# Gate, up and input-projection units with their products ordered by chunk and kind over three token blocks

## The edit

Within a unit the loops are turned: chunk, then kind of product, then token block. Three neighbouring matmuls have one weight and write to three banks. The gate and up units change from the third unit of each feed-forward stage on, the units of the input projection from the fifth on; in the latter the one wait for the evacuation stands ahead of the unit. In the third unit of a feed-forward stage, which follows a unit that is evacuated block by block, the three waits for the blocks stand before the first three products.

```diff
     def pe_unit(self, pe, n, after_chunk):
         self.units.ready(pe, n)
+        if n >= 4:
+            pe.wait_ge(self.unit_out, n + 3)
+            for c in range(KC):
+                slot, w = self.units.SPLIT[n % 4], slice(c * P, (c + 1) * P)
+                for k, (wt, xt) in enumerate(((self.units.hi, self.hand.u_hi), (self.units.hi, self.hand.u_lo),
+                                              (self.units.lo, self.hand.u_hi))):
+                    for b in range(NTB):
+                        mm = pe.matmul(self.ps[n % 2][:, b, 0:TB], wt[:, slot, w], xt[:, c, token_block(b)],
+                                       start=c == 0 and k == 0, stop=c == KC - 1 and k == 2)
+            mm.then_inc(self.units.used, 1)
+            return
         for b in range(NTB):
             pe.wait_ge(self.unit_out, 2 * b + n - 1 if n < 4 else n + 3)
             for c in range(KC):
...
                 first = s == 0 and u == 2
                 if not first:
                     wait(pe, up_out if u % 2 else gate_out, s * 2 + u // 2)
-                for b in range(NTB):
-                    if first:
-                        pe.wait_ge(gate_out if b == NTB - 1 else gate_block, 1 if b == NTB - 1 else b + 1)
-                    for c in range(KC):
-                        w = slice(c * P, (c + 1) * P)
-                        t = slice(b * TB, (b + 1) * TB)
-                        mm = mm3(pe, ps[:, b, 0:TB], w_hi[:, u % 3, w], w_lo[:, u % 3, w],
-                                 u_hi[:, c, t], u_lo[:, c, t], c == 0, c == KC - 1)
+                for c in range(KC):
+                    w = slice(c * P, (c + 1) * P)
+                    for n, (wt, xt) in enumerate(((w_hi, u_hi), (w_hi, u_lo), (w_lo, u_hi))):
+                        for b in range(NTB):
+                            if first and c == 0 and n == 0:
+                                pe.wait_ge(gate_out if b == NTB - 1 else gate_block, 1 if b == NTB - 1 else b + 1)
+                            mm = pe.matmul(ps[:, b, 0:TB], wt[:, u % 3, w], xt[:, c, token_block(b)],
+                                           start=c == 0 and n == 0, stop=c == KC - 1 and n == 2)
                 mm.then_inc(up_done, 1)
```

## What the kernel has to compute

```
f = swiglu(rmsnorm(h, ffn1_pre_g), ffn1_wg, ffn1_wu, ffn1_wd)   # width 2816
h = h + 0.5 * rmsnorm(f, ffn1_post_g)
u = rmsnorm(h, mix_pre_g)
c_q, c_kv, k_pe, rw, gates = split(u @ w_in)                    # 36 units of 128 columns
...                                                             # attention, RWKV, merge
f = swiglu(rmsnorm(h, ffn2_pre_g), ffn2_wg, ffn2_wu, ffn2_wd)
h = h + 0.5 * rmsnorm(f, ffn2_post_g)
...                                                             # per-layer embedding
```

## The kernel as it stood

| | |
|---|---|
| median of 3 runs | 3631.59 us (3630.19 to 3632.75) |
| profiled execution, its own time | 3632.45 us |
| profiled execution, span | 3630.7 us |
| mean granted TensorE clock | 0.959 |
| TensorE matmul busy | 3371.2 us (93%), 28,797 matmuls |
| TensorE weight load busy | 3031.0 us (83%), 28,797 loads |
| VectorE busy | 1678.8 us (46%) |
| ScalarE busy | 949.7 us (26%) |

### Its profile

One profiled execution on the slowest core, in us unless ns is written; L12 is line 12 of the kernel. 1 busy time (PEld: TensorE's weight loads), 2 busy tenths in 40 slices (PEclk: granted clock), 3 DMA queues, 4 the chain that ended last, 5 costly groups with the idle time before them and its releaser, 6 DMA issues. The chain is left out here.

```text
span 3630.7 us, 68886 instructions
## 1 busy us (share of the span) xinstructions
PE 3371.2 (93%) x28797; PEld 3031.0 (83%) x28797; DVE 1678.8 (46%) x3133; ACT 949.7 (26%) x1711; POOL 417.4 (11%) x474
## 2 busy tenths in 40 slices
PE   8999999999999799989998788879979999999886
PEld 7999999989999636766665677669969999999876
DVE  3344444363222144434445777755163453453554
ACT  3111111141000113544443343433231111111231
POOL 0000000011000002013332343420110000000112
PEclk9999999999999898999998899989989999999988
DMA  2111011133222203027553111013031111111132
GB/s 109 36 53 53 35 53 53 41 103 116 95 95 89 106 14 120 10 85 229 198 187 130 20 27 27 9 47 123 25 142 47 53 41 47 53 41 53 47 118 103
DMA packets 120260, 275.32 MB, mean 76 GB/s; under 512 B 45860, under 2 KB 61540, under 8 KB 119300
## 3 DMA queue, kind: packets, MB, share of 16 engines
q1 hardware_dynamic: 101540, 195.55, 15.7%
q0 software_dynamic: 18432, 75.51, 5.9%
HBM read 229.25 MB, written 41.63 MB: 75 GB/s over the span
## 5 line engine op out<-in xcount | busy, mean ns | idle before, releaser
L79 PE MATMUL f_psg<-f_u_hi,f_w_hi 128*128 128x352 f32 x1488 | 487.2, 327 | 32.8 <-DVE f_u_lo L359 23.2
L79 PE MATMUL f_psu<-f_u_hi,f_w_hi 128*128 128x352 f32 x1488 | 482.2, 324 | 0.0
L81 PE MATMUL f_psg<-f_u_hi,f_w_lo 128*128 128x352 f32 x1488 | 480.3, 323 | 0.0
L80 PE MATMUL f_psg<-f_u_lo,f_w_hi 128*128 128x352 f32 x1488 | 480.2, 323 | 0.0
L80 PE MATMUL f_psu<-f_u_lo,f_w_hi 128*128 128x352 f32 x1488 | 479.0, 322 | 0.0
L81 PE MATMUL f_psu<-f_u_hi,f_w_lo 128*128 128x352 f32 x1488 | 478.5, 322 | 0.0
L79 PE MATMUL f_psd<-f_hid_hi,f_w_hi 128*128 128x352 f32 x1056 | 343.5, 325 | 3.7 <-DVE f_w_lo L767 3.0
L751 ACT ACTIVATE f_w_hi<-f_raw 128x1024 fp32r<-128x1024 f32 x130 | 135.1, 1054 | 800.3 <-PE f_psg L81 295.7
L80 PE MATMUL f_psd<-f_hid_lo,f_w_hi 128*128 128x352 f32 x1056 | 340.3, 322 | 0.0
L81 PE MATMUL f_psd<-f_hid_hi,f_w_lo 128*128 128x352 f32 x1056 | 340.1, 322 | 0.0
L79 PEld LDWEIGHTS f_psg<-f_u_hi,f_w_hi 128*128 128x128 f32 x1488 | 281.4, 189 | 49.3 <-DVE f_u_lo L359 29.8
(11 more groups left out here) (438 smaller groups left out, 5991.4 us busy)
## 6 DMA issues: line engine op xcount, KB each, us to landing
f_raw<-in_ffn_gu SPq DMA_DIRECT2D x88, 512.0 KB, 4.2
f_raw<-in_ffn_d SPq DMA_DIRECT2D x44, 512.0 KB, 3.7
proj<-c_x SPq DMA_DIRECT2D x36, 528.0 KB, 2.7
f_raw<-in_w_in_units SPq DMA_DIRECT2D x36, 512.0 KB, 3.5
c_x<-proj SPq DMA_DIRECT2D x16, 528.0 KB, 4.1
h<-c_x SPq DMA_DIRECT2D x16, 528.0 KB, 2.9
mgw_raw<-in_merge_units SPq DMA_DIRECT2D x16, 512.0 KB, 4.7
plw_raw<-in_ple_units SPq DMA_DIRECT2D x8, 640.0 KB, 3.9
```

The costliest lines, as they stand in the source:

```text
L79: pe.matmul(out, w_hi, x_hi, start=start, stop=False)
L80: pe.matmul(out, w_hi, x_lo, start=False, stop=False)
L81: return pe.matmul(out, w_lo, x_hi, start=False, stop=stop)
```

## On the chip

New time over old: 1.0068, so slower.

| | before | after |
|---|---|---|
| median of 3 runs | 3631.59 us | 3657.06 us (3652.34 to 3659.89) |
| ratio, 95% interval | | 1.0068 [1.0051, 1.0085] |
| profiled execution: its own time, span | 3632.45, 3630.7 us | 3659.89, 3658.1 us |
| mean granted clock | 0.959 | 0.960 |
| TensorE matmul busy, count | 3371.2 us, 28,797 | 3396.4 us, 28,797 |

What follows compares the result with a forecast made beforehand. The prediction took TensorE to set the pace, with no idle time where the change acts. The reordering at about zero and 1.6 us of waits on 3631.6 gave about 3633 us, 8 in 10 between 3622 and 3650.

Steps and rivals of the forecast that it cites:

- a third product in a row with one weight: In the reordered units: a repeated weight costs what a new one costs, so a third in a row should gain nothing.
- the change of bank after each product: In the 116 reordered units: changing bank after each product instead of after 24, put at about zero.
- the sum's claim: Whole kernel: 3631.6 us before plus 1.6 us for two waits, about 3633 us, with nothing for the reordering itself.
- the rotation: In the 116 reordered units: three products with one weight side by side, bank changed after each, put at about zero.
- products of the feed-forward's down projection: Down products, bank change after six: 93 take 14.83 us, 159.5 ns each, 0.4 ns more than within a unit.
- The strongest way to the other side: Every reordered product pays 2.7 ns for its bank change: 8,352 products, 22 us slower, 3655 us; slower overall 0.18.
- The wait of the third unit in each feed-forward stage: The third unit may go on only when all three banks are evacuated: some 0.8 us twice, 1.6 us.

## Afterwards

### Why the prediction was wrong

The forecast was no change (3633 us, range 3622 to 3650); measured were 3657.06 us, a ratio of 1.0068. The main cause is the order in which the moving operands are read. With only that order changed, weights and banks left as they were, a unit of 72 products took 11.66 us instead of 11.45 and the kernel 3655.17 us. 2.9 ns for each of 8,352 products is 24 us of the 25.5.

- That a third product in a row with one weight gains nothing, since a repeated weight has a load and a duration of its own: right. With the weights alone in the new order the kernel took 3630.57 us, and a unit 11.45 us as before.
- That the change of bank after each product is worth about zero: right as far as it goes. With the banks alone rotating the kernel took 3631.69 us, ratio 1.000 [0.9985, 1.0015], and a unit 11.44 us.
- The step that failed is the sum's claim that these two were all that the new order changes in a product's cost: "I put the rotation at about zero" stood for the whole reordering. The moving operands were reordered too, and had no term. It should have read 2.9 ns x 8,352 = 24 us. The evidence used for it, products of the feed-forward's down projection at 159.5 ns with a bank change after six, could not show it, since those take three products in a row at one offset of the moving operand.
- The strongest way to the other side was given as 2.7 ns for each product, 22 us, 3655 us. Its size was almost that of the result, and its mechanism, a price of the bank change, is refuted by the run with the banks alone. The right number came from a wrong cause.
- The wait of the third unit in each feed-forward stage was put at 0.8 us twice. In the first stage that was right: 0.66 us of idle time, and 0.9 us more from this unit's start to the next, the slower pace taken off. In the second stage the idle time was 0.30 us, and the first products of the unit ran at the lower clock. That is not the new wait's doing by itself: with weights and moving operands reordered but the waits where they were, the same unit ran at the lower clock too (mean 0.64 from 2707 to 2713 us). It is a small term either way.

What the trace of before did hold is the pattern of distances: 161, 162, 156 ns where the number of the chunk plus that of the block is even, and 161, 155, 159 where it is odd, unit after unit. A distance that goes with the place of the moving read was a sign that its order might matter. How much a new order would cost could not be read from it.

Why the order costs is shown this far: with every moving read starting at a multiple of 256 bytes, new and old order take the same (11.360 us from first to last product in each of the projection's 32 units, 3644.13 and 3644.05 us for the kernel, one run each), while with the kernel's own starts, half of them 128 bytes off, they differ by 0.207 us. So the price of the order needs starts of both kinds. The start is not the whole of it: with all starts alike, units of the feed-forward stages took 11.360 or 11.441 us, in either order. Which part of the read path makes the price, and whether 256 bytes is the boundary that counts, was not tried and stays open.

### What to carry to other kernels

Turning a loop nest around a stream of matmuls reorders three things, the weights, the moving reads and the banks; give each a term of its own, and test them apart with kernels that take one order each. Where TensorE is busy throughout, 3 ns for each product decide, and they show in the distances of starts over a whole unit and not in the mean duration of one. Here, with blocks whose length leaves starts at two kinds of offset, reading three times at one offset before going on (159.0 ns for each product) was cheaper than changing the kind of start inside each three (161.8), and cheaper than rounding all starts (160.0 and more). Whether that holds for other lengths was not tried.

### What the runs showed of the hardware

- The distance between two matmuls of 352 columns, at a granted clock of 1.00, was 155 to 168 ns by place in the unit and went with the order of the moving reads. From first to last product, 94 of the 116 units before lie within 1 ns of 11.288 us and 112 of those after within 1 ns of 11.495. With all starts at multiples of 256 bytes the distance was a flat 160.0 ns in some units and 158 to 165 ns (161.1 in the mean) in others. The Trainium skill, page "TensorE: Matmul & The Clock Gate", section "Back-to-back issue gap", gives columns / 2.4 + 2.5 ns for an isolated gap, 149.2 ns here as an estimate from that page, and says that in a stream of weight loads and matmuls both set the spacing. The stream here is slower than the isolated gap by that estimate: 159.0 and 161.8 ns.
- The order of the weight loads did not matter (11.45 us a unit with three loads of one weight in a row, 11.45 before). The Trainium skill, page "TensorE: Matmul & The Clock Gate", section "Step-by-step: what each phase is for", says that weights and moving columns are read through two independent ports. The trace agrees in so far as a new order of the loads left every distance as it was (161, 162, 156 and 161, 155, 159 ns).
- Behind stretches in which TensorE waits, products can meet the lower clock, and not in every run. From 2700 to 2708 us of the profiled execution after, TensorE was busy for 5.85 of 8 us, and the third unit of the second feed-forward stage then began at the lower clock; so it did in the runs with the banks alone and with weights and moving operands reordered. In the execution before, with 5.67 of 8 us busy from 2683 to 2691 us, the clock was back at 1.00 when the unit began. Busy time of TensorE by stretch, after, and the mean clock in the column behind the count (0.5 is the lower level, 1.2 GHz):

```profile
2708.00:2713.00 5.00, 4.70 (x17) 0.55 0.27 75
2713.00:2718.00 5.00, 5.00 (x33) 1.00 0.60 243
```
